# An eight-core encoder block: where VectorE takes the scaling of a later tile and its table preparation within a step of the projection

## The diff under test

Nothing is added or removed; the 1065 instructions of DVE stay the same and the other engines' streams are the same. Within a step of DVE's loop two things move. `rope(i)` and `qt(i-1)` come ahead of `norm_dve(i+3)`, which stands now between `qt` and the u tiles. And the table preparation of a step (`pre0` to `pre8`) is emitted at the step's end, after the u tiles, and no more at its start.

```diff
             for i in range(NT):
+                if i == 4:
+                    DV.wait_ge(c2_in, 16)
+                if i + 1 < NT:
+                    evac(i + 1)
+                rope(i)
+                if i >= 1:
+                    qt(i - 1)
+                if i + 3 < NT:
+                    norm_dve(i + 3)
+                for blk, j in u_tiles(i):
+                    if j % 2:
+                        u_tile(blk, j)
                 if i == 10:
                     pre0()
...
                 if i == 24:
                     pre8()
-                if i == 4:
-                    DV.wait_ge(c2_in, 16)
-                if i + 1 < NT:
-                    evac(i + 1)
-                if i + 3 < NT:
-                    norm_dve(i + 3)
-                rope(i)
-                if i >= 1:
-                    qt(i - 1)
-                for blk, j in u_tiles(i):
-                    if j % 2:
-                        u_tile(blk, j)
```

## What the kernel has to compute

```python
h = rmsnorm(x, norm1_g[layer])
proj = h @ w_in[layer]
q, k, v, u, g_attn, g_ssm = jnp.split(proj, SPLITS, axis=-1)
q = partial_rope(q.reshape(b, L, N_HEADS, HEAD_DIM), cos, sin)
k = partial_rope(k.reshape(b, L, N_KV_HEADS, HEAD_DIM), cos, sin)
```

## Where the time went without the edit

| what | value |
|---|---|
| median of 3 runs | 1887.74 us (1887.57 to 1896.11) |
| the profiled execution, its own time | 1886.36 us |
| its span, slowest of 8 cores (core 1) | 1885.3 us; the others 1876.3 to 1883.5 us |
| PE busy | 1795.9 us (95%) |
| DVE, ACT, POOL busy | 844.6, 675.1, 449.9 us |
| mean granted TensorE clock, core 1 | 0.992 |

### Profiler output for the unedited kernel

How to read it: one execution, slowest core, us unless ns; L and a number is a source line. 1 busy time by engine, 2 the same in 40 slices (tenths; PEclk the granted TensorE clock), 3 DMA queues, 4 the chain that set the end, 5 groups by cost and what they waited for, 6 DMA issues and landing times.

```text
span 1885.3 us, 30747 instructions; the slowest of 8 cores (1876.3 to 1885.3 us)
## 1 busy us (share of the span) xinstructions
PE 1795.9 (95%) x10120; PEld 903.0 (48%) x10120; DVE 844.6 (45%) x1415; ACT 675.1 (36%) x1252; POOL 449.9 (24%) x465
## 2 busy tenths in 40 slices
PE   6989798799999999999999999999999999999998
PEld 3656455445555544444444444444444444444443
DVE  4887588646666625555632222322222222232222
ACT  3654498777777761101012121221212112121111
POOL 2000488645455523333430000000000000000000
PEclk9999899899999999999999999999999999999999
DMA  9533433674454459989899130212213022130201
GB/s 239 179 102 90 97 116 116 150 184 148 153 170 151 141 153 264 252 245 274 238 178 174 51 106 29 85 50 79 73 40 101 23 88 69 45 98 27 78 1 56
DMA packets 128796, 231.62 MB, mean 123 GB/s; under 512 B 51976, under 2 KB 87364, under 8 KB 121924
## 3 DMA queue, kind: packets, MB, share of 16 engines
q1 hardware_dynamic: 90724, 160.94, 27.4%
q0 software_dynamic: 24768, 28.88, 10.6%
q10 hardware_dynamic: 13152, 39.85, 5.7%
HBM read 174.59 MB, written 76.01 MB: 133 GB/s over the span
## 4 chain that ended last, share of the span: by engine, by line
PE 83%; DVE 4%; issue 4%; ACT 3%; DMA 3%; POOL 2%; SPq 0%; ACTq 0%; DVEq 0%; POOLq 0%
PE psum L787 16%; PE psum L770 16%; PE psum L775 16%; PE psum L596 11%; PE psum L707 6%; PE psum L721 6%; PE psum L436 2%; PE psum L476 2%; PE psum L693 2%; PE psum L613 1%; PE psum L479 1%; PE psum L408 1%; ACT arena L320 1%; PE psum L497 1%; DMA tabs<-arena 1%
## 5 line engine op out<-in xcount | busy, mean ns | idle before, releaser
L770 PE MATMUL psum<-arena 128*128 128x512 bf16 x1408 | 332.6, 379 | 1.8 <-DVE arena L1436 1.3
L775 PE MATMUL psum<-arena 128*128 128x512 bf16 x1408 | 332.6, 379 | 0.0
L1477 DVE TENSOR_TENSOR arena<-psum,arena 128x512 bf16<-128x512 f32 x176 | 121.8, 692 | 429.8 <-PE psum L775 418.5
L787 PE MATMUL psum<-arena 128*128 128x512 bf16 x1408 | 305.2, 379 | 0.0
L1029 ACT ACTIVATE arena<-psum 128x512 f32<-128x512 f32 x176 | 104.7, 596 | 439.2 <-PE psum L770 439.2
L596 PE MATMUL psum<-arena 128*128 128x512 bf16 x1024 | 232.8, 380 | 11.3 <-ACT arena L937 11.0
L770 PEld LDWEIGHTS psum<-arena 128*128 128x128 bf16 x1408 | 137.7, 98 | 168.3 <-issue 2.7
L775 PEld LDWEIGHTS psum<-arena 128*128 128x128 bf16 x1408 | 137.8, 98 | 166.1
L787 PEld LDWEIGHTS psum<-arena 128*128 128x128 bf16 x1408 | 137.8, 98 | 166.1
L1592 POOL TENSOR_SCALAR arena<-arena 128x1 f32<-128x1 f32 x64 | 12.2, 190 | 851.9 <-ACT arena L1037 517.7
L596 PEld LDWEIGHTS psum<-arena 128*128 128x128 bf16 x1024 | 99.4, 98 | 120.4 <-issue 14.0
(11 more groups left out here) (150 smaller groups left out, 2212.6 us busy)
## 6 DMA issues: line engine op xcount, KB each, us to landing
arena<-x SPq DMA_DIRECT2D x64, 512.0 KB, 6.6
arena<-x2s SPq DMA_DIRECT2D x64, 512.0 KB, 4.3
tabs<-arena SPq DMA_DIRECT2D x16, 1024.0 KB, 4.3
arena<-tabs SPq DMA_DIRECT2D x32, 512.0 KB
sgs<-arena ACTq DMA_DIRECT2D x16, 1024.0 KB, 6.6
arena<-sgs SPq DMA_DIRECT2D x16, 1024.0 KB, 11.7
x2s<-arena ACTq DMA_DIRECT2D x32, 512.0 KB, 8.7
y<-arena SPq DMA_DIRECT2D x32, 512.0 KB, 2.6
```

Source lines behind the costliest of these rows:

```text
L770: ins = PE.matmul(bank(mo % 2), lhsT=wfg[mo // 4][:, k, ms], rhs=hh[:, k, :], start=k == 0, stop=k == 7)
L775: ins = PE.matmul(bank(2 + mo % 2), lhsT=wfu[mo // 4][:, k, ms], rhs=hh[:, k, :], start=k == 0, stop=k == 7)
L787: ins = PE.matmul(bank(4 + half), lhsT=aT[:, mo, sub * 128:(sub + 1) * 128], rhs=wfd[mo // 4][:, mo % 4, half * 512:(half + 1) * 512], sta ...
L1477: DV.tensor_tensor(out=aT[:, mo, :], in0=bank(2 + mo % 2), in1=sgf[mo % 2], op=ALU.mult).then_inc(aT_done, 1)
```

## On the chip

New time over old: 0.9938, so faster.

The changed kernel takes 1879.27 us (median of 7 runs, lowest 1875.64) against 1888.1 us of the kernel before in the same comparison (median of 7, lowest 1886.97). The ratio on record is 0.9938, 95% interval 0.9919 to 0.9957: 0.62% faster, where the two medians alone give 0.47%. The forecast was 1877.9. The clean median of the changed kernel is 1878.94. The profiled execution took 1877.79 us.

A forecast was written before the change was run, and what follows sets the result against it. PE's waits in the projection, 17.3 us in excess, were taken as the ceiling of the gain. The terms 4.3 + 1.3 + 5.5 - 1.3 give 9.8, so 1887.7 - 9.8 = 1877.9 us, range 1874 to 1884.

The forecast's parts named there:

- Steps 3 to 8: PE's projection steps (step i transposes tile i+1): DVE no longer waits for ACT's root; 25.2 to 21.0 us, 4.3 gained.
- Steps 9 to 16: Projection: of 3.81 us of PE's waits, 0.5 in step 13 and 2.0 behind `pre_trig` stay; 1.3 gained.
- Steps 17 to 25: Projection: each preparation delays a later step's evacuation, 1.9 us of wait from `pre7`; 2.7 of 8.2 left, 5.5 gained.
- The clock: Projection: PE's granted clock may fall behind two kept waits of 2.0 and 1.9 us; 1.3 us taken off the gain.
- From the projection to the end: After step 25 everything waits for PE or follows it, so the projection's gain of 9.8 us goes to the end.
- Preparation eats it: Rival, chance 0.30: DVE lacks slack in steps 17 to 25, only steps 3 to 8 gain 4.3 us; 1883.4 us.
- Operations that do not overlap: Rival, chance 0.02: DVE operations start only at their predecessor's end, 4.5 of 9.8 us lost; 1882.4 us.
- x late: Rival, chance 0.04: landings of x above 12.8 us slow steps 3 to 8; at 18, the kernel takes 1890 us.
- the prediction's ring: Projection: freeing a buffer of x, then load, square and scaling four tiles later, takes 14.2 us, 3.55 a step.
- More than the sum: Rival, chance 0.14: ACT leaves step 14 early enough or the clock never falls; 11.1 to 14 us gained, 1874 to 1877.

The follow-up runs named there:

- rope alone: Changed kernel with the table preparation back at the start of its step, rope and `qt` still ahead of scaling: 1878.6 us, ratio 0.9945.
- the preparation alone: Changed kernel with scaling ahead of rope again as before, the table preparation still at the step's end: 1887.6 us, ratio 0.9991.
- two banks: Changed kernel with the transposes of x alternating between their two banks up to tile 9: 1878.75 us in one run.
- the spread kernel: Changed kernel with `pre0` to `pre8` and `pre_trig` put where PE's steps are longest and one table load later: 1877.94 us, ratio 0.9924.
- `pre7` and `pre8` later: Changed kernel with `pre7` in step 24, `pre8` in step 25 and the load that waits for `pre7` later: 1877.75 us, ratio 0.9931.
- `w_glu` later: Changed kernel with the load of `w_glu` issued in step 4 of the scan's loop instead of ahead of it: 1879.87 us, ratio 0.9938.

## Review

### Why the prediction was right, and where not

**Steps 3 to 8**, 4.3 forecast: 4.28. The mechanism is shown by rope alone (20.97 against 25.23) and its absence in the preparation alone (25.72). The bound behind it was also the one named: steps 6 to 8 take 3.77, 3.45 and 3.63, about 0.5 of catching up and then 3.54 on average, and with two banks they fall to DVE's own string, 3.36 to 3.39. DVE's string of 3.39 agrees with the 3.37 that came from starts before ends. The Trainium skill, page "VectorE: DVE Perf Modes", section "The DRAIN you can't avoid", says that the next operation does not start until the pipeline is empty, and adds that a next operation that is not held starts earlier. The trace agrees with the addition: the scaling at 47.90 with 0.75 ends at 48.65 by its row, and the evacuation starts at 48.57. The prediction drew on the first half alone; its estimate by that, 3.67, did not come.

**Steps 9 to 16**, 1.3 forecast: 0.94. The wait ahead of step 14 was mis-sized: step 13 lost 5.89 - 5.06 = 0.83 and not 0.5. Step 15 lost 2.04 (2.0 forecast). Rope alone shows what the moved preparation has to do with it: there these two steps lose 0.01 and 1.00, so the whole of the first and half of the second are its. The other half goes when `pre_trig` moves too: in the spread kernel both steps take PE's own 5.06 and 4.22.

**Steps 17 to 25**, 5.5 forecast: 5.55. Steps 19, 20, 23 and 24 lose 0.26, 0.29, 1.87 and 0.26 against PE's own 5.06 and 4.22, where 0.2, 0.3, 1.9 and 0.3 were named. The sum is right, but here a step of the mechanism failed: the prediction put all the waits there down to the place of the preparation. By the table of four orders rope alone gives 3.95 here (2.25 beside the 1.7 of the clock), as in this stretch too DVE had waited for ACT's root (2.1 in three waits between 104 and 161 us on core 1, none in the changed kernel), and the preparation adds 1.6.

**The clock** is the term that failed. The prediction took 1.3 for two waits of 2.0 and 1.9, behind each of which the clock might fall. They measured 1.78 and 1.70, and it fell behind neither on any of the eight cores, nor behind the 40 waits of 1.70 to 1.79 in the runs with `pre7` and `pre8` later, with two banks and with `w_glu` later. The price was mis-sized as well: the 1.7 was read on step 25, and a fall in step 15 cost the kernel before nothing, as shown above. So the sum for the projection was 10.8 and not 9.8: the 11.1 without this term, less 0.4 in steps 9 to 16. Here lies what the preparation's move gives: on cores without a fall of the clock rope alone is even 0.3 shorter (120.8 against 121.1), but it keeps the 2.30 ahead of step 25, and four of its cores pay 1.7 for it. The two kernels' times don't differ by what their intervals can tell.

**From the projection to the end.** The prediction said that the gain goes to the end. In the profiled execution 9.8 of core 1's 10.8 do; but the time is that of the slowest of eight cores, and core 7, which had not lost the clock before, was 7.6 ahead at the projection's end and 1.8 behind at the scan's. The comparison's medians differ by 8.8. By these the forecast came within 1.4 of the measured time by two errors of opposite sign, that is in part by luck: the projection gave 1.0 more than the sum, and some 2 did not arrive. The second error is not shown, though. It rests on one execution of each kernel and on two medians. Over the clean executions whose cores are on record, the mean core took 1884.2 before (22 executions, in the comparison of the two-bank run) and 1872.5 after (6): 11.7 less, and no less than the 10.6 by which the mean core's stretch from step 2 to step 26 shrank. The ratio's interval, 8 to 15 us, takes in all of these. The forecast was also made on one core that had lost 1.6 to the clock; cores 5 and 7, which had lost nothing to it, gained 9.1 and 9.2 up to step 26.

**The rivals.** Preparation eats it: false, steps 17 to 25 gained 5.55. Operations that do not overlap: false, by the starts above. x late: in the changed kernel it cost PE nothing, but its mechanism is there. The longest landing of x up to 100 us is 12.1 to 14.2 by core (10.5 to 12.0 before), and ACT, which waited up to 1.5 in all for x between 25 and 62 us before, waits 1.7 to 3.5; steps 3 to 8 still take 20.95 to 20.97 on all cores. In other runs with rope ahead single cores do lose by it: core 7 of rope alone, where ACT waits 6.2, takes 22.03, and core 4 of the spread kernel 22.89. So the loads of x are close to being the next bound of these steps; the prediction's ring had put them just at the new pace. More than the sum: in the projection nearly (10.8 against 9.8 forecast and 11.1 asked), by the missing clock term; the times cannot tell it.

**Open.** Why the scan stage takes 314 on some cores and up to 321 on others was not settled. The wait for table 1 is part of it and `w_glu` part of that wait, but taking it away moved the wait to a later table. The store of K pieces takes SP 9.6 to 12.7 after the change and 7.9 to 11.2 before, and mostly least on the core that issues it earliest (core 7 before, core 0 after); whether the cores disturb each other there was not tried.

### What to carry to other kernels

An in-order engine that waits for the slower result first and does ready work second ties two engines with time to spare into a loop; put the ready work first and look for the loop that binds next, here through one bank. Work that has no partner in a step is best put where the step's own slack covers it, which the limit "start of the step to the latest harmless evacuation" told to 0.1 us in four of the five places where it forecast a wait. Before a transfer is moved ahead of another on a queue, look what it waits for: whatever stands behind it will wait for that as well.

### What the runs showed of the hardware

- Behind PE's wait of some 2.3 in step 15 of the kernel before, the granted clock fell for about 3.5 us on 4 of 8 cores; behind that of the same length ahead of its step 25 on 6 of 8; behind the 2.3 of rope alone on 4 of 8; behind the 2.7 and the 2.1 of the preparation alone on the same 4 of 8. Behind the 1.8 and the 1.7 of the changed kernel it fell on none of 8. The same wait goes either way on the cores of one execution. What a fall costs depends on what follows: 1.7 where PE had no wait behind it (rope alone), nothing where the waits of the next step took it up (step 15 of the kernel before).
- Eight small stores (L354) took SP 7.9 us to issue on one core of the kernel before and 12.7 on one of the changed kernel, with the same bytes.
- The table store at the scan's entry landed 15.4 after its issue on core 7 of the changed kernel, where the median of its 16 table stores is 4.1; the next table load started 0.07 after that landing.
